# First FFN: sixteen pairs of up panels as seven half-size products of sums, and another order of the mixer's steps

## The chip, the cores and the metric

One Trainium2 chip, all 8 cores. Each core computes 64 of the 512 output rows (OWN) but carries the whole 512-row window (T) that these need, so all cores run the same program on differently shifted inputs and never exchange data. The metric is the device time in microseconds of the slowest core.

## What is computed

One layer of a decoder trunk in float32: a SwiGLU feed-forward block, a mixer with two branches, a second SwiGLU block and a last norm.

```
x = x + 1/2 * swiglu(rms_norm(x, g1), w_gate, w_up, w_down)     # d_model 1024, d_ff 2816
h = rms_norm(x, g2);  p = h @ w_in                              # 9320 columns, cut among all branches
A = mamba2(z, x|B|C, dt)        # depthwise conv of 4 taps, chunked scan, gated group norm
B = attention over the 128 keys that an indexer's top-k keeps    # 16 heads, ALiBi
x = x + W_o(sigmoid(g_A) * (A @ W_pA) + sigmoid(g_B) * (B @ W_pB))
x = x + 1/2 * swiglu(rms_norm(x, g3), ...);  out = rms_norm(x, g4)

def swiglu(x, w_gate, w_up, w_down):
    return (silu(x @ w_gate) * (x @ w_up)) @ w_down
```

## The kernel before, in words

**Panels.** All weights come as panels of 128 partitions by 1024 float32 (512 KB), each loaded by one DMA of SyncE (`load`, L557 to L570) into the next of a ring of `raw` slots. Up to the mixer there are four slots; more are opened as memory of earlier stages comes free (`RAW_SLOTS`). `STEPS` is the order of all work; each engine's queue is a loop over it, so that the order in which an engine issues is fixed by hand, and semaphores tie the engines together.

**Windowed steps** (`up1`, `down1`, `ki`, `key`, `B`, `x`) work on all 512 columns, to better than a single fp32r pass. ScalarE copies the panel into `wH` (rounded to fp32r, `split_hi`, L713), VectorE takes raw minus wH into `wL` (`split_lo`, L969), and TensorE makes three products of 512 columns for each of the 8 blocks of 128 rows: high by high, high by low, low by high (`window`, L1339 to L1351). Both splits run up to five panels ahead (`split_ahead`); the list `HOLD` names steps at which they do not. The activations are split in the same way (`aH`, `aL`).

**First FFN.** `up1` steps come in pairs, gate and up panel of 128 hidden channels, f = 0 to 21. VectorE takes each product out of PSUM with a multiplication by `rstd` (`evac`, L980, called by `hidden`, L985), ScalarE makes the SiLU (L775), GpSimd the product `hid` (L637), ScalarE its high part `hH` (L779), GpSimd its low part `hL` (L640). Then come 24 `down1` steps, three for each of the 8 output blocks, of 8, 7 and 7 hidden blocks; the first of each of these three waits for the low parts.

**Mixer, second FFN.** From `tok.0` on the order is the text `MIXER_ON`. Steps `own`, `att`, `ssm`, `out`, `up2`, `down2` work on the core's own 64 columns with float32 panels read straight from their slots (`own`, L1362 to L1371): a slot is free again when TensorE has used it. The slots for the attention's arrays open after `pv.3`; those of the last window (the memory of `aH` and `aL`) during and after `x.15`.

## Time and profile before

| | us |
|---|---|
| median of 3 runs | 754.0 (753.5 to 755.28) |
| the profiled execution | 754.09 |
| its span, first to last instruction, core 6 (slowest) | 752.2 |
| spans of the eight cores | 749.0 to 752.2 |
| TensorE busy | 730.9 (97%) |
| VectorE, ScalarE, GpSimd busy | 346.0, 268.0, 107.3 |

The profile covers one execution on the slowest core. About 1.9 us of the execution lie outside of the span. Busy times of TensorE come from modelled ends of matmuls that overlap one another: the distance between their starts is what one costs.

### The profile page before, as it was taken

The numbers are of one execution on the slowest core, as the hardware profiler recorded it, in microseconds if no ns is written. First come the engines' busy times: TensorE is split into PE (matmuls) and PEld (weight loads), VectorE is DVE, ScalarE is ACT, GpSimd is POOL, SyncE is SP. The second block draws the span as 40 slices with busy tenths as digits, with TensorE's granted clock in tenths as the row PEclk, the third lists the DMA queues.
The fourth block names the chain that finished last, engine by engine and source line by source line (L and its number), as shares of the span: only waits on it lengthen the run. The fifth ranks groups of instructions, "written<-read, shape, count | busy, mean of one in ns | idle before, by whom it ended". The sixth has DMA issues, their size and how long they took to land.

```text
span 752.2 us, 9854 instructions; the slowest of 8 cores (749.0 to 752.2 us)
## 1 busy us (share of the span) xinstructions
PE 730.9 (97%) x3943; PEld 547.9 (73%) x3943; DVE 346.0 (46%) x497; ACT 268.0 (36%) x372; POOL 107.3 (14%) x133
## 2 busy tenths in 40 slices
PE   8999999999999999999999999999999999889975
PEld 7788888888888888888887767787676776456543
DVE  4844343343343333334327769988657635321101
ACT  5632232232222222223233333747668625211002
POOL 2034222222222200000015000113012001100000
PEclk9999999999999999999999999999999999999999
DMA  8433322322322232232259744751934799999995
GB/s 237 155 112 93 112 85 85 111 85 86 110 86 80 101 97 97 87 105 74 97 185 322 225 163 136 227 169 36 318 122 141 211 317 312 310 347 303 343 342 160
DMA packets 36093, 127.55 MB, mean 170 GB/s; under 512 B 4224, under 2 KB 4544, under 8 KB 36048
## 3 DMA queue, kind: packets, MB, share of 16 engines
q1 hardware_dynamic: 35712, 126.80, 52.0%
q8 instruction: 32, 0.52, 0.3%
q0 software_dynamic: 192, 0.11, 0.1%
q14 instruction: 13, 0.11, 0.0%
q10 hardware_dynamic: 144, 0.02, 0.0%
HBM read 126.64 MB, written 0.26 MB: 169 GB/s over the span
## 4 chain that ended last, share of the span: by engine, by line
PE 87%; DMA 7%; DVE 3%; ACT 1%; issue 1%; SPq 0%; POOL 0%; DVEq 0%
PE bank L1345 21%; PE bank L1346 21%; PE bank L1347 21%; PE bank L1369 12%; DMA raw<-w 5%; DMA xT<-xT_in 2%; PE bank L1529 1%; PE bank L1453 1%; PE bank L1511 1%; PE bank L1552 1%; PE bank L1506 1%; PE bank L1358 1%; PE bank L1359 1%; PE bank L1360 1%; DVE yc L1012 1%
## 5 line engine op out<-in xcount | busy, mean ns | idle before, releaser
L1345 PE MATMUL bank<-aH,wH 128*128 128x512 f32 x520 | 209.0, 402 | 0.0
L1346 PE MATMUL bank<-aL,wH 128*128 128x512 f32 x520 | 206.1, 396 | 0.0
L1347 PE MATMUL bank<-aH,wL 128*128 128x512 f32 x520 | 206.1, 396 | 0.0
L977 DVE TENSOR_TENSOR wL<-raw,wH 128x1024 fp32r<-128x1024 f32 (+3 forms) x92 | 117.5, 1282 | 162.2 <-ACT wH L721 161.4
L1345 PEld LDWEIGHTS bank<-aH,wH 128*128 128x128 f32 x520 | 97.9, 188 | 27.6 <-issue 4.5
L1347 PEld LDWEIGHTS bank<-aH,wL 128*128 128x128 f32 x520 | 97.9, 188 | 23.8
L1346 PEld LDWEIGHTS bank<-aL,wH 128*128 128x128 f32 x520 | 98.0, 188 | 23.7 <-issue 0.7
L721 ACT ACTIVATE wH<-raw 128x1024 fp32r<-128x1024 f32 (+3 forms) x92 | 93.4, 1024 | 55.3 <-PE bank L1347 53.1
L1369 PE MATMUL bank<-raw,aS 128*64 128x256 f32 x704 | 82.9, 383 | 3.4 <-DMA raw<-w 3.3
L1369 PEld LDWEIGHTS bank<-raw,aS 128*64 128x64 f32 x704 | 48.8, 137 | 33.2 <-issue 9.0
L1346 PE MATMUL bank<-hL,wH 128*128 128x512 f32 x176 | 69.8, 396 | 0.0
L1345 PE MATMUL bank<-hH,wH 128*128 128x512 f32 x176 | 69.8, 396 | 0.0
L1347 PE MATMUL bank<-hH,wL 128*128 128x512 f32 x176 | 69.8, 396 | 0.0
L637 POOL TENSOR_TENSOR hid<-gate_a,up_s 128x512 f32<-128x512 f32 x22 | 28.4, 1292 | 179.2 <-DVE up_s L983 146.7
L779 ACT ACTIVATE hH<-hid 128x512 fp32r<-128x512 f32 x22 | 13.9, 632 | 110.5 <-POOL hid L637 110.5
L1345 PEld LDWEIGHTS bank<-hH,wH 128*128 128x128 f32 x176 | 33.2, 188 | 8.1
L1347 PEld LDWEIGHTS bank<-hH,wL 128*128 128x128 f32 x176 | 33.1, 188 | 8.1
L1346 PEld LDWEIGHTS bank<-hL,wH 128*128 128x128 f32 x176 | 33.1, 188 | 8.1
L775 ACT ACTIVATE gate_a<-gate_s 128x512 f32<-128x512 f32 x22 | 13.9, 632 | 54.4 <-DVE gate_s L983 54.4
L983 DVE TENSOR_TENSOR up_s<-bank,rstd 128x512 f32<-128x512 f32 x22 | 15.2, 691 | 37.9 <-PE bank L1347 37.9
L1012 DVE SCALAR_TENSOR_TENSOR yc<-xp,convc,yc 128x512 f32<-128x512 f32 x40 | 30.3, 758 | 2.6 <-ACT yc L888 1.8
L640 POOL TENSOR_TENSOR hL<-hid,hH 128x512 fp32r<-128x512 f32 x22 | 28.5, 1297 | 17.8 <-ACT hH L779 17.8
(255 smaller groups left out, 715.5 us busy)
## 6 DMA issues: line engine op xcount, KB each, us to landing
raw<-w SPq DMA_DIRECT2D x219, 512.0 KB, 7.8
raw<-w SPq DMA_DIRECT2D x16, 448.0 KB, 3.1
xT<-xT_in SPq DMA_DIRECT2D x4, 512.0 KB, 9.5
raw<-w SPq DMA_DIRECT2D x4, 256.0 KB, 7.8
raw<-w SPq DMA_DIRECT2D x2, 444.0 KB, 3.0
raw<-w SPq DMA_DIRECT2D x1, 296.0 KB, 2.5
outT<-xsk SPq DMA_DIRECT2D x2, 128.0 KB, 1.8
convc<-convc POOLq DMA_DIRECT2D x1, 60.0 KB, 2.5
```

What stands on the lines that cost most here:

```text
L637: gp.tensor_tensor(hid[:], gate_a[:], up_s[:], ALU.mult).then_inc(hid_done, 1)
L640: gp.tensor_tensor(hL[:, f], hid[:], hH[:, f].bitcast(F32), ALU.subtract).then_inc(hlo_done, 1)
L721: A(wH[SPLIT_OF[p]][:, 0:WIDTH[p]], raw[SLOT_OF[p]][:, 0:WIDTH[p]], ACT.Copy).then_inc(hi_done, 1)
L775: A(gate_a[:], gate_s[:], ACT.Silu).then_inc(silu_done, 1)
L779: A(hH[:, f], hid[:], ACT.Copy).then_inc(hhi_done, 1)
L977: V.tensor_tensor(wL[SPLIT_OF[p]][:, 0:WIDTH[p]], raw[SLOT_OF[p]][:, 0:WIDTH[p]], wH[SPLIT_OF[p]][:, 0:WIDTH[p]].bitcast(F32), ALU.subtrac ...
L983: return V.tensor_tensor(dst, out_of(step)[:, 0:cols.stop - cols.start], rstd[:, cols], ALU.mult)
L1012: chain.link(STT(y, xp[n % 2][:, k:k + T], convc[:, blk, k:k + 1], y, ALU.mult, ALU.add))
L1345: mm(out, h, rh(b), start=first and b == 0, stop=False)
L1346: mm(out, h, rl_(b), start=False, stop=False)
L1347: ins = mm(out, l, rh(b), start=False, stop=last and b == blocks - 1)
L1369: ins = mm(out[half * OWN:half * OWN + OWN, 0:UNIT // 2], acts[:, 2 * k + b], cols[:, b, :, half], start=k == 0 and b == 0, stop=k == k_la ...
```

## The change

The gate and up panels of pairs f = 6 to 21 (`PAIR0` = 6) are no longer two windowed steps. Seen together they are a 1024 by 256 matrix that meets 1024 by 512 activations. Both are cut in halves, and the four quarter results are made of seven products (in Winograd's form) instead of eight: of half the depth (4 blocks), 128 columns of weights or of sums and differences of weights, and 256 columns of activations or of sums and differences of these.

- **Activations.** Since the sums mix columns, the activations must be normalised first: VectorE makes `yn` (8 instructions of 128x512, steps up1 4 and 5), GpSimd four sums of 128x1024, ScalarE and VectorE the high and low parts of seven operands `t` of 128x1024 (steps up1 6 to 9).
- **Weights.** Each pair needs seven operands of 128x512: three are parts of the panels, four are sums (two on GpSimd, `sums_13`; two on VectorE, `sums_24`), and each is split into `opH` (ScalarE) and `opL` (VectorE). They lie in 13 places that go round. The operands of f + 1 are made in the turn of f.
- **Products.** Seven of 4 x 3 matmuls of 256 columns for each pair, over all eight PSUM banks; the seventh and fourth of a pair follow in the next pair's turn.
- **Results.** ScalarE copies products 1 and 5 to SBUF; VectorE makes c11, u2, u3, c12, c21 (one input in PSUM, 256 columns each), GpSimd `cross` and c22 (256 columns) and `hid`.
- **Hidden.** `hid` keeps all 22 blocks. Their high and low parts are made only at the end (in the turn of pair 21 and the first down steps), the low ones now on VectorE; TensorE waits for them block by block.
- **Mixer.** `MIXER_ON`, `ROUNDS` and `HOLD` are other lists of the same steps.

```diff
+PAIR0 = 6
+HALF = T // 2
...
-ROUNDS = [0, 0, 3, 3, 2, 2, 3, 1, 1, 0, 1, 0, 0, 0, 0, 0, 0, 0, 0, 0, 0, 0, 0, 0]
+ROUNDS = [0, 0, 3, 1, 2, 1, 3, 1, 2, 2, 1, 0, 0, 0, 0, 0, 0, 0, 0, 0, 0, 0, 0, 0]
...
-x.8 ptr.1 logit.3 state.1 pv.0 y.1
-x.9 logit.4 ptr.2 ptr.3 xtr.8
-x.10 xtr.9 csq.2 own.gs0.0 own.gs0.1 own.gs0.2 own.gs0.3 pv.1 logit.5 cb.2 ptr.4
-x.11 logit.6 btr.2 ptr.5 gss.1 logit.7 own.gs1.0 own.gs1.1 own.gs1.2 own.gs1.3
-B.3 pv.2 ptr.6 xtr.10 att.0.0 xtr.11 ptr.7
-C.3 turn.z3 pv.3 att.0.1 att.1.0 att.2.0 att.1.1
-x.12 state.2
-x.13 att.3.0 xtr.12 y.2 btr.3 att.2.1 att.3.1
-x.14 csq.3 ssm.0.1
-x.15 ssm.1.1 xtr.13 ssm.0.0 gss.2 ssm.2.1 xtr.14 cb.3 ssm.1.0 ssm.2.0 ssm.3.0 xtr.15 ssm.4.0 state.3 ssm.3.1 y.3 gss.3
...
+x.8 ptr.3 logit.5
+x.9
+x.10 own.gs0.0 own.gs0.1 own.gs0.2 own.gs0.3 own.gs1.0 own.gs1.1 own.gs1.2 own.gs1.3 pv.1 turn.z3 xtr.8 att.0.0 ptr.4
+btr.2 cb.2 gss.1
+x.11 logit.6 logit.7 ptr.5 att.0.1 pv.2
+B.3 ptr.6 ptr.7 xtr.9
+C.3 att.1.0 pv.3 att.2.0 xtr.10 xtr.11
...
+x.12 csq.3 state.2 att.3.0 att.1.1 y.2 att.2.1 btr.3 att.3.1
...
+x.15 ssm.0.0 xtr.12 ssm.1.0 gss.2 xtr.13 xtr.14 ssm.2.0 xtr.15 ssm.0.1 cb.3 ssm.3.0 state.3 y.3 ssm.1.1 ssm.4.0
...
+STEPS = [s for s in STEPS if s[0] != "up1" or s[1] < 2 * PAIR0]
+STEPS += [s for f in range(PAIR0, KF) for s in (("up1", 2 * f), ("up1", 2 * f + 1), ("pair", f))]
...
+PAIRED = {PANEL[("up1", j)] for j in range(2 * PAIR0, 2 * KF)}
+PAIR_ORDER = []
+for _f in range(PAIR0, KF):
+    _behind = [(7, _f - 1), (4, _f - 1)] if _f > PAIR0 else []
+    if _f < KF - 1:
+        PAIR_ORDER += [(1, _f), (2, _f)] + _behind[:1] + [(5, _f), (6, _f)] + _behind[1:] + [(3, _f)]
+    else:
+        PAIR_ORDER += [(1, _f), (2, _f)] + _behind[:1] + [(5, _f), (6, _f), (3, _f)] + _behind[1:] + [(7, _f), (4, _f)]
+PAIR_COUNT = {p: n + 1 for n, p in enumerate(PAIR_ORDER)}
+OPERAND_OF = {1: 0, 2: 1, 5: 2, 6: 3, 3: 4, 7: 5, 4: 6}
+PRODUCT_OF = {k: m for m, k in OPERAND_OF.items()}
+MADE = [0, 1, 2, 3, 6, 4, 5]
+OPERANDS, SPARE = 13, 5
...
+FILL = [0, 1, 2, 5, 3, 6, 4]
+_filled = [(_f, k) for _f in range(PAIR0, KF) for k in FILL]
+USED_BEFORE = {w: PAIR_ORDER[n - OPERANDS] if n >= OPERANDS else None for n, w in enumerate(_filled)}
...
+NORMAL = {4: range(KD // 2), 5: range(KD // 2, KD)}
+T_STAGES = {6: [("t", 1), ("t", 2)], 7: [("t", 3), ("t", 5)], 8: [("t", 6), ("t", 7)], 9: [(PAIR0, 0), (PAIR0, 1), ("t", 4)],
+            10: [(PAIR0, 2), (PAIR0, 3), (PAIR0, 4)], 11: [(PAIR0, 6), (PAIR0, 5)]}
...
+        hid = sb("hid", [KF, T])
+        place[0] = hL_at + PAIR0 * 4 * T
+        aH0, aL0 = sb("aH0", [KD, T], F32R), sb("aL0", [KD, T], F32R)
...
+                elif BEFORE[p] in PAIRED:
+
+                    sp.wait_ge(op_lo, max(LOW_COUNT[(BEFORE[p] // 2, k)] for k in (5, 6)))
...
+            def sums_13(f):
+
+                wait_raw(pool, f, 0)
+                wait_raw(pool, f, 1)
+                gate, up = raw_of(f, 0), raw_of(f, 1)
+                wait_operand(pool, f, 2)
+                gp.tensor_tensor(opF[operand(f, 2)][:], up[:, 0:UNIT], up[:, UNIT:], ALU.add).then_inc(pool_sums, 1)
+                wait_operand(pool, f, 5)
+                gp.tensor_tensor(opF[operand(f, 5)][:], gate[:, 0:UNIT], up[:, 0:UNIT], ALU.subtract)\
+                    .then_inc(pool_sums, 1)
+
+            def c22(f):
+                pool.wait_ge(pair_read, READ_COUNT[("u3", f)])
+                pool.wait_ge(copied, COPY_COUNT[("fifth", f)])
+                pool.wait_ge(hid_done, f)
+                gp.tensor_tensor(up_s[:, HALF:], u3[:], fifth[:], ALU.add).then_inc(mixed, 1)
+
+            def cross_sum(f):
+                pool.wait_ge(pair_read, READ_COUNT[("u2", f)])
+                pool.wait_ge(copied, COPY_COUNT[("fifth", f)])
+                if f > PAIR0:
+                    pool.wait_ge(pair_read, READ_COUNT[("c12", f - 1)])
+                gp.tensor_tensor(cross[:], u2[:], fifth[:], ALU.add).then_inc(mixed, 1)
+
+            def pair_hidden(f):
+                pool.wait_ge(silu_done, f + 1)
+                pool.wait_ge(mixed, MIXED_COUNT[("c22", f)])
+                pool.wait_ge(pair_read, READ_COUNT[("c21", f)])
+                gp.tensor_tensor(hid[:, f], gate_a[:], up_s[:], ALU.mult).then_inc(hid_done, 1)
...
+                if step == ("up1", 5):
+
+                    pool.wait_ge(yn_made, KD)
+                    t = {m: tF[m][:] for m in (4, 5, 6, 7)}
+                    gp.tensor_tensor(t[5], y_block(yn, "y12"), y_block(yn, 1), ALU.subtract).then_inc(pool_sums, 1)
+                    pool.wait_ge(pool_sums, 1)
+                    gp.tensor_tensor(t[6], y_block(yn, 3), t[5], ALU.subtract).then_inc(pool_sums, 1)
+                    pool.wait_ge(pool_sums, 2)
+                    gp.tensor_tensor(t[4], y_block(yn, 2), t[6], ALU.subtract).then_inc(pool_sums, 1)
+                    gp.tensor_tensor(t[7], y_block(yn, 3), y_block(yn, "y12"), ALU.subtract).then_inc(pool_sums, 1)
+                if step == ("up1", 9):
+                    sums_13(PAIR0)
+                if kind == "pair":
+                    f = step[1]
+                    if f < PAIRS_LAST:
+                        sums_13(f + 1)
+                    if f > PAIR0:
+                        c22(f - 1)
+                    cross_sum(f)
+                    if f > PAIR0:
+                        pair_hidden(f - 1)
+                if step == ("down1", 0):
+                    c22(PAIRS_LAST)
+                    pair_hidden(PAIRS_LAST)
...
+                act.wait_ge(pair_done, PAIR_COUNT[(1, PAIRS_LAST) if f < 2 * SPARE else (5, PAIRS_LAST)])
+                A(hH[:, f], hid[:, f], ACT.Copy).then_inc(hhi_done, 1)
...
+            def high_operand(f, k):
+                q = operand(f, k)
+                if k in (0, 1, 6):
+                    wait_raw(act, f, k == 6)
+                    wait_operand(act, f, k)
+                    src = raw_of(f, k == 6)[:, UNIT:] if k else raw_of(f, 0)[:, 0:UNIT]
+                else:
+                    act.wait_ge(pool_sums if k in (2, 5) else s24_done, 2 * (f - PAIR0) + (1 if k in (2, 3) else 2) + (4 if k in (2, 5) else 0))
+                    src = opF[q][:]
+                A(opH[q][:], src, ACT.Copy).then_inc(op_hi, 1)
+
+            def copy_first(f):
+                act.wait_ge(pair_done, PAIR_COUNT[(1, f)])
+                if f > PAIR0:
+                    act.wait_ge(pair_read, READ_COUNT[("u2", f - 1)])
+                A(first[:], region_of(1, f), ACT.Copy).then_inc(copied, 1)
...
+            def copy_fifth(f):
+                act.wait_ge(pair_done, PAIR_COUNT[(5, f)])
+                if f > PAIR0:
+                    act.wait_ge(mixed, MIXED_COUNT[("cross", f - 1)])
+                    act.wait_ge(mixed, MIXED_COUNT[("c22", f - 1)])
+                A(fifth[:], region_of(5, f), ACT.Copy).then_inc(copied, 1)
...
+                elif kind == "pair":
+                    f = step[1]
+                    if f < PAIRS_LAST:
+                        if f == PAIR0:
+                            copy_first(f)
+                        high_operand(f + 1, 0)
+                        high_operand(f + 1, 1)
+                        if f > PAIR0:
+                            silu_pair(f - 1)
+                            copy_first(f)
+                        else:
+                            copy_fifth(f)
+                        high_operand(f + 1, 2)
+                        high_operand(f + 1, 3)
+                        if f > PAIR0:
+                            copy_fifth(f)
+                        for k in (6, 4, 5):
+                            high_operand(f + 1, k)
+                    else:
+                        silu_pair(f - 1)
+                        copy_first(f)
+                        high_hidden(0)
+                        high_hidden(1)
+                        split_hi(2 * KF + 1)
+                        copy_fifth(f)
+                        for b in range(2, 9):
+                            high_hidden(b)
+                        split_hi(2 * KF + 2)
+                elif kind == "down1" and step[1] < 3:
+
+                    if step[1] == 0:
+                        for b in range(9, 12):
+                            high_hidden(b)
+                        silu_pair(PAIRS_LAST)
+                        for b in range(12, 15):
+                            high_hidden(b)
+                        split_hi(2 * KF + 3)
+                        for b in range(15, KF - 1):
+                            high_hidden(b)
+                    elif step[1] == 1:
+                        high_hidden(KF - 1)
+                        split_hi(2 * KF + 4)
...
+            def low_hidden(f):
+                dve.wait_ge(hhi_done, f + 1)
+                V.tensor_tensor(hL[:, f], hid[:, f], hH[:, f].bitcast(F32), ALU.subtract).then_inc(hlo_done, 1)
+
+            def low_operand(f, k):
+                q = operand(f, k)
+                dve.wait_ge(op_hi, HIGH_COUNT[(f, k)])
+                if k in (0, 1, 6):
+                    src = raw_of(f, k == 6)[:, UNIT:] if k else raw_of(f, 0)[:, 0:UNIT]
+                else:
+                    src = opF[q][:]
+                V.tensor_tensor(opL[q][:], src, opH[q][:].bitcast(F32), ALU.subtract).then_inc(op_lo, 1)
...
+                V.tensor_tensor(s2, s1, gate[:, 0:UNIT], ALU.subtract).then_inc(s24_done, 1)
+                wait_operand(dve, f, 4)
+                dve.wait_ge(s24_done, 2 * (f - PAIR0) + 1)
+                V.tensor_tensor(s4, gate[:, UNIT:], s2, ALU.subtract).then_inc(s24_done, 1)
...
+                V.tensor_tensor(gate_s[:, 0:HALF], region_of(2, f), first[:], ALU.add).then_inc(pair_read, 1)
...
+                    if step[1] == SUMS:
+                        sums_24(PAIR0)
+                    for which, k in T_STAGES.get(step[1], []):
+                        low_t(k) if which == "t" else low_operand(which, k)
+                elif kind == "pair":
+                    f = step[1]
+                    if f > PAIR0:
+                        c12(f - 1)
+                    if f < PAIRS_LAST:
+                        low_operand(f + 1, 0)
+                        low_operand(f + 1, 1)
+                        c11(f)
+                        sums_24(f + 1)
+                        if f > PAIR0:
+                            sum_u3(f - 1)
+                        low_operand(f + 1, 2)
+                        low_operand(f + 1, 3)
+                        sum_u2(f)
+                        low_operand(f + 1, 6)
+                        if f > PAIR0:
+                            c21(f - 1)
+                        low_operand(f + 1, 4)
+                        low_operand(f + 1, 5)
+                    else:
+                        c11(f)
+                        low_hidden(0)
+                        sum_u3(f - 1)
+                        low_hidden(1)
+                        split_lo(2 * KF + 1)
+                        sum_u2(f)
+                        low_hidden(2)
+                        c12(f)
+                        c21(f - 1)
+                        for b in range(3, 8):
+                            low_hidden(b)
+                        split_lo(2 * KF + 2)
+                elif kind == "down1" and step[1] < 3:
+
+                    if step[1] == 0:
+                        for b in range(8, 12):
+                            low_hidden(b)
+                        sum_u3(PAIRS_LAST)
+                        low_hidden(12)
+                        c21(PAIRS_LAST)
+                        for b in range(13, 15):
+                            low_hidden(b)
+                        split_lo(2 * KF + 3)
+                        for b in range(15, KF - 1):
+                            low_hidden(b)
+                    elif step[1] == 1:
+                        low_hidden(KF - 1)
+                        split_lo(2 * KF + 4)
...
+            def pair_product(m, f):
+
+                out, owner = region_of(m, f), OWNER[(m, f, "pair")]
+                if owner is not None:
+                    for s, count in left(owner):
+                        pe.wait_ge(s, count)
+                k = OPERAND_OF[m]
+                pe.wait_ge(op_lo, LOW_COUNT[(f, k)])
+                if f == PAIR0:
+                    pe.wait_ge(op_lo, LOW_COUNT[("t", m)])
+                h, l = opH[operand(f, k)], opL[operand(f, k)]
+                for b in range(KD // 2):
+                    cols = slice(b * P, (b + 1) * P)
+                    mm(out, h[:, cols], tH[m][:, b], start=b == 0, stop=False)
+                    mm(out, h[:, cols], tL[m][:, b], start=False, stop=False)
+                    ins = mm(out, l[:, cols], tH[m][:, b], start=False, stop=b == KD // 2 - 1)
+                    if m == 3 and b == 0:
+
+                        ins.then_inc(panel_done, 2)
+                ins.then_inc(pair_done, 1)
+
...
+                if step == ("down1", 1):
+                    pair_product(4, PAIRS_LAST)
...
-                    if n == 0:
-                        pe.wait_ge(hlo_done, b0 + THIRDS[e])
-                    window(step, lambda b: hH[:, b0 + b], lambda b: hL[:, b0 + b], THIRDS[e], first=e == 0, last=e == 2)
+                    window(step, lambda b: hH[:, b0 + b], lambda b: hL[:, b0 + b], THIRDS[e], first=e == 0, last=e == 2,
+                           hidden=b0 if n == 0 else None)
```

## Rows read from the trace of the kernel before

**Rows 1.** The page's busy times, share of the span and instructions.
```profile
PE 730.9 (97%) x3943; PEld 547.9 (73%) x3943; DVE 346.0 (46%) x497; ACT 268.0 (36%) x372; POOL 107.3 (14%) x133
```
**Rows 2.** Engines by stretch: from:to, length, busy (instructions), clock, DMA share, GB/s.
```profile
20.00:262.00 242.00, 242.00 (x1033) 194.25 (x1032) 98.34 (x97) 75.35 (x97) 58.64 (x49) 1.00 0.30 99
262.00:385.00 123.00, 123.00 (x531) 99.11 (x530) 41.87 (x46) 32.23 (x40) 1.86 (x4) 1.00 0.28 94
385.00:634.00 249.00, 248.16 (x1486) 181.07 (x1486) 174.25 (x291) 131.21 (x185) 36.25 (x39) 1.00 0.66 209
634.00:740.00 106.00, 93.35 (x759) 53.81 (x761) 20.48 (x47) 16.45 (x30) 4.71 (x6) 0.98 0.98 320
```
**Rows 3.** What TensorE waited for, whole span: us in total, times, longest.
```profile
PE bank L1369 <- DMA raw<-w: 6.6, 12, 1.0
```
**Rows 4.** TensorE in order of time, three 512-column matmuls: start, duration.
```profile
434.22 0.40 PE L1345 MATMUL bank<-aH,wH 128*128 128x512 f32 x1
434.45 0.40 PE L1346 MATMUL bank<-aL,wH 128*128 128x512 f32 x1
434.69 0.39 PE L1347 MATMUL bank<-aH,wL 128*128 128x512 f32 x1
```
**Rows 5.** The same view, token steps, 296 columns.
```profile
385.59 0.30 PE L1360 MATMUL bank<-wL,aH 128*128 128x296 f32 x1
385.73 0.30 PE L1358 MATMUL bank<-wH,aH 128*128 128x296 f32 x1
385.86 0.30 PE L1359 MATMUL bank<-wH,aL 128*128 128x296 f32 x1
```
**Rows 6.** Groups by form: busy us, mean ns, idle before: narrow matmuls.
```profile
L1369 PE MATMUL bank<-raw,aS 128*64 128x256 f32 x704 | 82.9, 383 | 3.4 <-DMA raw<-w 3.3
L1453 PE MATMUL bank<-aS,raw 128*128 128x67 f32 x64 | 7.7, 273 | 0.0
```
**Rows 7.** Groups by form: VectorE, ScalarE and GpSimd operations like those of the change.
```profile
L1096 DVE TENSOR_TENSOR wL<-raw,wH 128x512 fp32r<-128x512 f32 x2 | 1.4, 688 | 0.6 <-ACT wH L795 0.6
L1253 DVE TENSOR_TENSOR yv<-bank,xsk 128x256 f32<-128x256 f32 x4 | 1.7, 422 | 8.7 <-PE bank L1541 8.7
L779 ACT ACTIVATE hH<-hid 128x512 fp32r<-128x512 f32 x22 | 13.9, 632 | 110.5 <-POOL hid L637 110.5
L769 ACT ACTIVATE tm<-bank 128x256 f32<-128x256 f32 x4 | 1.5, 384 | 12.4 <-PE bank L1369 12.4
L721 ACT ACTIVATE wH<-raw 128x1024 fp32r<-128x1024 f32 x73 | 75.7, 1046 | 2.2 <-PE bank L1360 2.2
L637 POOL TENSOR_TENSOR hid<-gate_a,up_s 128x512 f32<-128x512 f32 x22 | 28.4, 1292 | 179.2 <-DVE up_s L983 146.7 <-ACT gate_a L775 28.0 <-issue 4.5
L703 POOL TENSOR_TENSOR xsk<-xsk,gains 128x256 f32<-128x256 f32 x2 | 1.2, 613 | 95.6 <-ACT squares L959 95.6
```
**Rows 8.** VectorE in order of time: start, duration.
```profile
35.13 0.69 DVE L983 TENSOR_TENSOR gate_s<-bank,rstd 128x512 f32<-128x512 f32 x1
38.64 1.23 DVE L977 TENSOR_TENSOR wL<-raw,wH 128x1024 fp32r<-128x1024 f32 x1 [2.82 <-ACT wH L721]
39.78 0.68 DVE L983 TENSOR_TENSOR up_s<-bank,rstd 128x512 f32<-128x512 f32 x1
...
43.55 1.54 DVE L977 TENSOR_TENSOR wL<-raw,wH 128x1024 fp32r<-128x1024 f32 x1 [3.08 <-ACT wH L721]
...
516.22 1.53 DVE L1012 SCALAR_TENSOR_TENSOR yc<-xp,convc,yc 128x512 f32<-128x512 f32 x2
517.78 1.66 DVE L1013 SCALAR_TENSOR_TENSOR yc<-xp,convc,yc 128x512 f32<-128x512 f32 x1
```
**Rows 9.** GpSimd in order of time, beside rows 8.
```profile
35.18 1.29 POOL L637 TENSOR_TENSOR hid<-gate_a,up_s 128x512 f32<-128x512 f32 x1 [27.97 <-ACT gate_a L775]
...
42.70 1.29 POOL L640 TENSOR_TENSOR hL<-hid,hH 128x512 fp32r<-128x512 f32 x1 [0.81 <-ACT hH L779]
...
517.06 1.84 POOL L689 TENSOR_TENSOR M<-M,cbm 128x512 f32<-128x512 f32 x1 [3.97 <-ACT M L746]
```

299 lines of the change are left out of this document (233 added, 66 removed).

## The prediction

> **What bounds the kernel now.** I read the busy shares first [rows 1]: TensorE 97%, VectorE 46%. Then the stretches [rows 2]: from 20 to 634 us TensorE is never idle for more than a microsecond in all, at a granted clock of 1.00, while the DMA share is 0.30 in the first FFN. So in that stage only TensorE's own work counts, and the first FFN is a prefix: what it gains or loses moves all that follows. From 634 to 740 us it is otherwise: the DMA share is 0.98 at 320 GB/s, and TensorE has 12.7 us idle there [rows 2], of which 6.6 in the whole span are booked to panels that had not landed [rows 3]. This tail ends with the last panel plus some 10 us.
>
> **Matmuls.** A 512-column matmul starts every 0.2345 us [rows 4]: a panel of 24 takes 5.62 us (0.234 each), a pair 11.25, the sixteen 179.9. Nothing in this trace has 128 weight columns and 256 fp32r columns. The nearest row is the 296-column matmul, one per 0.1365 us [rows 5], 0.46 ns a column, so 118.5 ns for 256. On one side stands the float32 pass of 256 columns with a 64-column load, 82.9 us / 704 = 118 ns [rows 6]; on the other the matmul of 67 columns with a full load, 7.7 / 64 = 120 ns [rows 6]: a load is hidden down to about there. I take 118.5: 12 matmuls make a product of 1.42 us, 84 a pair of 9.95 us. If TensorE alone counted, the pairs would take 159.2 us in place of 179.9: **-20.7 us**.
>
> **VectorE and GpSimd.** In a turn VectorE now has nine 512-wide operations with both inputs in SBUF (seven low parts, two sums) at 0.69 us, and five 256-wide ones from PSUM at 0.42 [rows 7]: 8.3 us recorded, against 4.0 in the pair before. GpSimd has three of 1.29 (two sums, `hid`) and two of 256 columns, 0.61 by the nearest row and at most half of 1.29 [rows 7]: 5.1 us. ScalarE has seven high parts and a SiLU at 0.63 and two copies at 0.38 [rows 7], 5.8 us. Each alone is below 9.95. But VectorE and GpSimd don't run side by side. A split of 1024 takes 1.23 us alone and 1.54 when it starts 0.44 us before the end of a GpSimd operation; that one isn't stretched [rows 8, 9]. The other way, GpSimd's operation of 517.06 took 1.84 in place of 1.29 because a two-input operation of VectorE held until 517.75, and the next of VectorE, issued at 517.78, took 1.66 in place of 0.77: it waited for GpSimd's end at 518.90 [rows 8, 9]. So they take turns, and only some 0.14 us at the start of each waiting operation is hidden. An operation with an input in PSUM is free of it: `gate_s` at 35.13 took 0.69 wholly beside GpSimd's 35.18 [rows 8, 9]. The Trainium skill has this as a rule against such a change (SBUF — State Buffer, "Who interferes with whom"): a VectorE instruction with two SBUF inputs and a GpSimd instruction that reads SBUF exclude each other for the whole instruction. The trace agrees, with the numbers just given.
>
> What a turn costs, then, when both always have work: nine VectorE operations at 0.69 - 0.14 = 0.55 (4.95), three of GpSimd at 1.15 (3.45), two at 0.49 (0.98): 9.4 us in which the way to SBUF is taken. To it come three PSUM operations that nothing covers (c11, u3, u2: GpSimd has nothing to do then; a start overlaps the end before by 0.09, as at 39.78 [rows 8], which leaves 0.33 each): 1.0. Where VectorE follows itself, 0.61 instead of 0.55, and s4 waits for s2: 0.3. Last, `lo6` waits for its high part, which stands in ScalarE's queue behind `copy_fifth`, and that waits for GpSimd's c22, which waits for u3: by the order of starts 0.2 to 0.4. **T = 10.9 to 11.2; I take 11.2**, as every operation also carries two to five waits. Lower end 10.5 (the uncovered ones partly covered, no wait for `copy_fifth`), upper end 12.0 (below). Against TensorE's 9.95 this is the bound, and it is what a pair cost before (11.25).
>
> **The whole first FFN**, from the end of up panel 11. (1) Preparation: from the end of panel 5 on, VectorE has 4 normalisations (0.77 each [rows 8], 3.1), three splits (3.7), seven low `t` (1.23 each, 8.6) and nine operations for pair 6 (5.4), GpSimd four sums of 1024 (2.4 each, an estimate by twice 1.29 less one start, 9.7) and six others (7.7). Taking turns that is 38.2, less some 2.5 of hidden starts, plus about 2.6 of the six evacuations that lie uncovered: 38.3 us after panel 5. TensorE's six panels take 33.7: VectorE is 4.7 late. Pair 6's own operands are there in time. (2) The turn of pair 6 lacks three PSUM operations and two of GpSimd: 9.3, to 14.0. (3) Thirteen turns T until the operands of pair 20 are whole, and 1.7 to the first of pair 21: 15.7 + 13T. TensorE catches up with VectorE on the way and waits for it. With T = 11.2, pair 21 starts at 161.3; TensorE alone would be there at 146.4. (4) From there before: 8 products (11.4), down1.0, the late product, down1.1 and down1.2 (5.6, 1.4, 4.9, 4.9) would give 28.2 without a wait. But VectorE is still 9.7 us into the last operands; only then come c12, ScalarE's SiLU, copy, two high parts and the first split of a down panel (0.6, 0.4, 1.2, 1.0), and the low split (1.2): down1.0 starts at 14.5 in place of 11.4. Low parts of 22 hidden blocks (0.61 each, were GpSimd's) and four splits then go through VectorE in 20 us beside c22 and `hid`: another 3 us. So 34.2. The sum is 15.7 + 145.6 + 34.2 = 195.5. Before: 179.9 + 5.6 + 4.9 + 4.9 = 195.3. **First FFN: +0.2 us**; each 0.1 us of T is worth 1.3 us.
>
> Costed at nothing: DMA (share 0.30 [rows 2]; a slot is now free when the last low operand is made, a turn before it is wanted; if the panels came late, each would cost up to its 1.6 us); the removed evacuations and low parts of GpSimd (they lay beside TensorE); eight PSUM banks in place of four (each is read at least 2 us before its next product while VectorE lags under 8 us).
>
> **Mixer.** Up to `pv.3` TensorE has the same steps but for two `att` panels more (8 x 0.118 = 0.95 each [rows 6]) and two transpositions of 4 passes less (about 0.12 a pass [rows 6]): +0.9 us. From `pv.3`, where five slots open, the DMA runs full to the end, and it then has two panels less before it: 2 x 0.52 MB / 320 GB/s = 3.3 us. So **-2.4 us**. Between 385 and 634 us there is no idle time of TensorE to win [rows 2]; own steps are bundled more (z2, z3 and ga1 before B.2), top-k rounds end in the same step x.10. Bound: -5 (the DMA starts earlier) to +5 (12 ready panels more or less at x.15).
>
> **Sum.** 754.1 (profiled; the median is 754.0) + 0.2 - 2.4 = **752 us**.
>
> **The rivals.** *TensorE bound:* the turns cost GpSimd and VectorE less than I sum. With T = 10.5 it is 752 - 13 x 0.7 = 743; at T below 9.95 TensorE sets the pace and the sum is 754.1 - 20.7 - 2.4 + 1 (down1's start) = 732. For it: each engine's own sum is under 9.95, and idle periods of the lock may fall where I put uncovered operations. Against it: rows 8 and 9, where no overlap of the two is seen. *Slower, by the tie at the end of a turn:* `cross` on GpSimd and `lo6` on VectorE become ready within 0.02 us by my order of starts. If `cross` wins each time, `lo6` waits 0.4 us more; with 0.05 more for each operation's waits T is 11.6 to 12.0, and the time 757 to 762. It decides from T = 11.4. *The product is no cheaper:* if something other than columns set the pace and 256 of them cost as much as 512, a pair would take 84 x 0.2345 = 19.7 us and the kernel 754 + 16 x 8.4 = 889. Rows 5 and 6 speak against it, with full loads 0.137 and 0.12 apart.
>
> **How the numbers follow.** Forecast with T 10.9 to 11.5 and a mixer of -5 to +2: 747 to 757, chance 0.50, of it 0.25 below 752.5, 0.15 within, 0.10 above. Faster rival (T below 10.9) 0.25, 732 to 747. Slower rival 0.23, above 757. No cheaper product 0.02. A measurement tells about 0.2%, 1.5 us. Faster 0.50, same 0.15, slower 0.35. The range leaves out the ends of both rivals: 736 to 761.
>
> **What would show it.** Distance from one first product of a pair to the next in the middle of the stage: 11.2 (9.95 if TensorE is the bound, 11.6 and more if the tie is lost). VectorE busy near 100% there, its 512-wide low parts at a mean well over 0.69, those from PSUM at 0.42; TensorE waiting for `opL`, about 0 in the first pairs and 1.2 us a turn in the last. Matmuls of 256 columns 0.1185 apart. Down1.0 starting some 3 us after the last product. The DMA share near 1 from `pv.3` on. Wrong would be the whole if VectorE's low parts stay at 0.69 beside GpSimd.

## The result, and the profile after

| | before | changed |
|---|---|---|
| device time, median (lowest to highest) | 754.46 us (753.5 to 755.28) | 761.0 us (759.48 to 762.27) |
| ratio, 95% interval | | 1.0081 (1.0066 to 1.0097) |
| profiled execution, its own time | 754.1 us | 759.74 us |
| mean span of the eight cores | 750.6 us | 755.9 us |

The changed kernel is slower by 0.8%, where 752 us had been forecast. The medians here and below are of all runs, but a ratio leaves out disturbed ones, of which one of the changed kernel took 827 us: between the medians the loss is 6.5 us, by the ratio it is 6.1. On the chip where it was timed again (e12) the kernel before takes 757 us and the changed kernel 761.35, a ratio of 1.0051 (1.0039 to 1.0063); there it is slower too.

Where it went is read off in the order of the prediction. First the page's shares, which answer to [rows 1], and its two groups of the new stage:

```profile
PE 718.1 (95%) x4519; PEld 567.7 (75%) x4519; DVE 492.0 (65%) x694; ACT 313.1 (41%) x491; POOL 183.3 (24%) x179
...
L1775 PE MATMUL bank<-tH,opH 128*128 128x256 f32 x448 | 128.1, 286 | 15.2 <-DVE opL L1284 14.7
```

TensorE is busy for 12.8 us less than before and yet the span is longer. The stretches of [rows 2] say where (from:to, length, then busy time of TensorE, its loads, VectorE, ScalarE and GpSimd, clock, DMA share, GB/s; core 7):

```profile
20.00:262.00 242.00, 224.55 (x1586) 207.34 (x1585) 227.81 (x269) 108.71 (x195) 130.65 (x92) 1.00 0.28 92
262.00:385.00 123.00, 120.64 (x518) 96.12 (x518) 57.72 (x71) 42.16 (x59) 5.39 (x4) 1.00 0.32 98
385.00:634.00 249.00, 248.75 (x1496) 184.67 (x1495) 173.42 (x291) 131.70 (x185) 36.67 (x41) 1.00 0.67 208
634.00:740.00 106.00, 93.70 (x729) 55.94 (x727) 20.33 (x45) 15.26 (x28) 4.72 (x6) 0.92 0.98 323
```

From 20 to 262 us VectorE went from 98 to 228 us and GpSimd from 59 to 131, and TensorE, which was never idle there, is idle for 17.5 us. What it waits for most (whole span; us, times, longest); the kernel before waited for nothing of this kind in the first FFN, and 6.6 us for panels in its tail [rows 3]:

```profile
PE bank L1775 <- DVE opL L1284: 14.7, 14, 1.4
PE bank L1807 <- DVE gsil L1710: 4.5, 4, 2.2
PE bank L1955 <- ACT yc L927: 3.1, 1, 3.1
PE bank L1754 <- DVE hL L1275: 2.4, 4, 0.7
PE bank L1754 <- ACT fifth L998: 2.2, 1, 2.2
```

The matmuls themselves came out as costed: one of 256 columns every 0.118 us, answering to [rows 4 and 5] (start, duration):

```profile
98.31 0.28 PE L1775 MATMUL bank<-tH,opH 128*128 128x256 f32 x1
98.42 0.28 PE L1776 MATMUL bank<-tL,opH 128*128 128x256 f32 x1
98.54 0.28 PE L1777 MATMUL bank<-tH,opL 128*128 128x256 f32 x1
98.66 0.28 PE L1775 MATMUL bank<-tH,opH 128*128 128x256 f32 x1
```

The turn is the distance between two first products that waited for `opL`:

```profile
200.80 0.36 PE L1775 MATMUL bank<-tH,opH 128*128 128x256 f32 x1 [1.07 <-DVE opL L1284]
212.32 0.36 PE L1775 MATMUL bank<-tH,opH 128*128 128x256 f32 x1 [1.06 <-DVE opL L1284]
```

So **T = 11.53 us**, the same between all waiting pairs from 120 to 247 us, against 11.25 for a pair before. VectorE in the end of one such turn, and GpSimd beside it (start, duration, idle before and releaser):

```profile
206.07 0.41 DVE L1310 TENSOR_TENSOR u<-bank,first 128x256 f32<-128x256 f32 x1
206.66 1.19 DVE L1284 TENSOR_TENSOR opL<-raw,opH 128x512 fp32r<-128x512 f32 x1 [0.17 <-ACT opH L985]
207.77 0.41 DVE L1330 TENSOR_TENSOR up_s<-bank,u 128x256 f32<-128x256 f32 x1
208.10 2.38 DVE L1284 TENSOR_TENSOR opL<-opF,opH 128x512 fp32r<-128x512 f32 x2
210.41 0.41 DVE L1324 TENSOR_TENSOR gate_s<-bank,cross 128x256 f32<-128x256 f32 x1
210.74 3.12 DVE L1284 TENSOR_TENSOR opL<-raw,opH 128x512 fp32r<-128x512 f32 x2
```
```profile
204.49 1.11 POOL L776 TENSOR_TENSOR up_s<-u,fifth 128x256 f32<-128x256 f32 x1 [2.69 <-DVE u L1318]
206.56 0.73 POOL L783 TENSOR_TENSOR cross<-u,fifth 128x256 f32<-128x256 f32 x1 [0.96 <-DVE u L1310]
208.35 1.58 POOL L789 TENSOR_TENSOR hid<-gate_a,up_s 128x512 f32<-128x512 f32 x1 [1.05 <-DVE up_s L1330]
209.89 1.73 POOL L767 TENSOR_TENSOR opF<-raw 128x512 f32<-128x512 f32 x1
```

The low part of operand 6, `lo6`, is the operation at 206.66; around it stand `u2` (206.07), `c21` (207.77) and `c12` (210.41). VectorE is never idle here but for the 0.17 us booked to `opH`. Two low parts from SBUF take 3.12 us where they would take 1.28, and operations with an input in PSUM keep their 0.41. At 206.56 `cross` starts 0.10 us ahead of `lo6` (206.66), which then takes 1.19 us in place of 0.69: the tie of the prediction's second rival, and `cross` won it.

The milestones, core 7 (us), with those of the kernels that follow:

| | first `down1.0` matmul | first `tok.0` | last x.15 matmul | span |
|---|---|---|---|---|
| before | 258.4 | 382.1 | 632.1 | 751.0 |
| changed | 261.8 | 390.3 | 635.8 | 758.0 |
| new order alone (e2) | 258.7 | 382.4 | 627.9 | 746.4 |
| changed, operand 6 first (e3) | 252.9 | 381.5 | 627.0 | 746.1 |
| and weight sums on VectorE (e7) | 243.7 | 372.3 | 617.8 | 740.0 |
| and `hid` on VectorE (e9) | 237.7 | 365.6 | 611.0 | 733.6 |

### The profile page after: what moved, and what is told of

Read it like the earlier page. It is cut to its first block, busy times and chain, and to the rows that moved or that the text cites. A ratio compares the mean times of both kernels' runs of the same rounds, so it can differ in the third digit from the quotient of the medians.

```text
span 758.0 us, 11659 instructions; the slowest of 8 cores (753.3 to 758.0 us)
## 1 busy us (share of the span) xinstructions
PE 718.1 (95%) x4519; PEld 567.7 (75%) x4519; DVE 492.0 (65%) x694; ACT 313.1 (41%) x491; POOL 183.3 (24%) x179
## 4 chain that ended last, share of the span: by engine, by line
PE 60%; DVE 3%; ACT 1%; issue 1%; DVEq 0%; ACTq 0%
PE bank L1807 17%; PE bank L1754 11%; PE bank L1755 11%; PE bank L1756 11%; PE bank L1973 2%; PE bank L1996 1%; PE bank L1955 1%; PE bank L1897 1%; DVE hL L1275 1%; PE bank L1796 1%; PE bank L1950 1%; PE bank L1798 1%; PE bank L1797 1%; PE bank L2001 1%; PE bank L1965 1%
## 5 line engine op out<-in xcount | busy, mean ns | idle before, releaser
L1775 PE MATMUL bank<-tH,opH 128*128 128x256 f32 x448 | 128.1, 286 | 15.2 <-DVE opL L1284 14.7
L1776 PE MATMUL bank<-tL,opH 128*128 128x256 f32 x448 | 126.0, 281 | 0.0
L1777 PE MATMUL bank<-tH,opL 128*128 128x256 f32 x448 | 125.9, 281 | 0.0
L1754 PE MATMUL bank<-aH,wH 128*128 128x512 f32 x264 | 106.6, 404 | 0.0
L1756 PE MATMUL bank<-aH,wL 128*128 128x512 f32 x264 | 104.7, 396 | 0.0
L1755 PE MATMUL bank<-aL,wH 128*128 128x512 f32 x264 | 104.6, 396 | 0.0
L1775 PEld LDWEIGHTS bank<-tH,opH 128*128 128x128 f32 x448 | 84.7, 189 | 20.4 <-issue 19.6
L1776 PEld LDWEIGHTS bank<-tL,opH 128*128 128x128 f32 x448 | 84.9, 189 | 0.1
L1777 PEld LDWEIGHTS bank<-tH,opL 128*128 128x128 f32 x448 | 84.8, 189 | 0.0
L1284 DVE TENSOR_TENSOR opL<-opF,opH 128x512 fp32r<-128x512 f32 x64 | 66.7, 1083 | 0.0
L1755 PEld LDWEIGHTS bank<-aL,wH 128*128 128x128 f32 x264 | 49.8, 189 | 11.6 <-issue 0.2
```

The costliest lines, as they stand in the source:

```text
L1284: V.tensor_tensor(opL[q][:], src, opH[q][:].bitcast(F32), ALU.subtract).then_inc(op_lo, 1)
L1754: mm(out, h, rh(b), start=first and b == 0, stop=False)
L1755: mm(out, h, rl_(b), start=False, stop=False)
L1756: ins = mm(out, l, rh(b), start=False, stop=last and b == blocks - 1)
L1775: mm(out, h[:, cols], tH[m][:, b], start=b == 0, stop=False)
L1776: mm(out, h[:, cols], tL[m][:, b], start=False, stop=False)
```

## The experiments

The theory: VectorE and GpSimd take turns at the SBUF, a turn is the sum of their exclusive times plus what nothing covers, and this sum lies above TensorE's. Its rivals: the mixer's order makes the loss; VectorE alone is full; the tie has no part in it. Runs e1 to e4 were timed on a chip where the kernel before takes 754.5 us, the others on two chips where it takes 757 (e9 and e10 on one, the rest on the other). Ratios are to the kernel before, timed beside on the same chip.

**e1: the pairs with the old order of the mixer.** The lists `MIXER_ON`, `HOLD`, `ROUNDS` and `LAST_CONV, LAST_SILU` are those of the kernel before.

```diff
-x.15 ssm.0.0 xtr.12 ssm.1.0 gss.2 xtr.13 xtr.14 ssm.2.0 xtr.15 ssm.0.1 cb.3 ...
+x.15 ssm.1.1 xtr.13 ssm.0.0 gss.2 ssm.2.1 xtr.14 cb.3 ssm.1.0 ssm.2.0 ...
```

> The changed kernel with the mixer's four lists (order, rounds, hold, last convolution) of the kernel before; only the sixteen pairs differ from before. Theory (the pairs cost, the order is nearly neutral): the first token step starts about 7 us later than before, as in the changed kernel, and nothing after it moves; 761 to 762 us, a ratio to before of 1.009 to 1.010. Rival (the new order is what makes the kernel slower, by its tail): the ratio is below 1.003.

Measured 762.52 us, ratio 1.0098 (1.0084 to 1.0112). TensorE's waits for `opL` are 14.7 us as in the changed kernel. The pairs cost the whole loss and a little more: +7.4 us. The rival "the order makes the loss" falls.

**e2: the new order with the old first FFN.** The same four lists, the other way round.

```diff
-x.15 ssm.1.1 xtr.13 ssm.0.0 gss.2 ssm.2.1 xtr.14 cb.3 ssm.1.0 ssm.2.0 ...
+x.15 ssm.0.0 xtr.12 ssm.1.0 gss.2 xtr.13 xtr.14 ssm.2.0 xtr.15 ssm.0.1 cb.3 ...
```

> The kernel before with the mixer's four lists of the changed kernel, no pairs. By the two traces of core 7 the stretch from the first token step to the end of x.15 is 4.4 us shorter and the rest 3.2 longer: 753.3 us, ratio 0.998. My prediction had 2.4 us less: 752.1, ratio 0.997. Rival (the order is what costs): over 757, ratio above 1.004.

Measured 752.93 us, ratio 0.9976 (0.9967 to 0.9985): -1.8 us by the ratio. As means of the eight cores, the last matmul of x.15 starts at 628.6 us in place of 632.7, and from there to the end of the span it takes 119.5 us in place of 117.9. The two effects, +7.4 and -1.8, make 5.6, near the 6.1 measured together.

**e3: the high part of operand 6 ahead of the copy of the fifth product.** ScalarE's two steps change places, so `lo6` need not wait behind `copy_fifth`.

```diff
+                        high_operand(f + 1, 6)
                         if f > PAIR0:
                             copy_fifth(f)
-                        for k in (6, 4, 5):
+                        for k in (4, 5):
                             high_operand(f + 1, k)
```

> The changed kernel, where ScalarE makes the high part of operand 6 before it copies product 5, so that VectorE's low part of operand 6 can start at once after u2, ahead of GpSimd's cross sum. Theory (the two engines exclude each other and a turn is the sum of what they do in turn, with 0.4 us lost at this tie): a turn falls from 11.53 to about 11.1 us, 13 or 14 turns give 5.5 us back: 755.5, ratio to before 1.001. Rival (a turn is set by something else, TensorE's waits are only where it shows): no change, 761.

Measured 752.15 us, ratio 0.9961 (0.9948 to 0.9974), 8.9 us less than the changed kernel and more than the 5.5 expected. The turn is 10.99 us, expected about 11.1 (first products at 183.61, 194.60, 205.58, 216.57, 227.56) and TensorE's waits for `opL` are halved:

```profile
PE bank L1776 <- DVE opL L1285: 7.6, 13, 1.2
```

Thirteen turns by 0.54 are 7.0 us, and the mean span of the eight cores is 7.8 us shorter. The same end of a turn, VectorE and then GpSimd:

```profile
199.87 0.41 DVE L1311 TENSOR_TENSOR u<-bank,first 128x256 f32<-128x256 f32 x1
200.21 0.68 DVE L1285 TENSOR_TENSOR opL<-raw,opH 128x512 fp32r<-128x512 f32 x1
200.81 0.41 DVE L1331 TENSOR_TENSOR up_s<-bank,u 128x256 f32<-128x256 f32 x1
201.14 2.59 DVE L1285 TENSOR_TENSOR opL<-opF,opH 128x512 fp32r<-128x512 f32 x2
```
```profile
200.36 1.12 POOL L783 TENSOR_TENSOR cross<-u,fifth 128x256 f32<-128x256 f32 x1 [0.96 <-DVE u L1311]
```

`lo6` now follows at once, wins, and is unstretched. `cross` waits for its end and does its own work beside `c21` (200.81), which reads PSUM and does not mind.

**e4: GpSimd's two weight sums as operations that only write.** Each becomes two memsets of 0.53 us; the sums themselves are left out, so the results mean nothing.

```diff
-                gp.tensor_tensor(opF[operand(f, 2)][:], up[:, 0:UNIT], up[:, UNIT:], ALU.add).then_inc(pool_sums, 1)
+                chain.link(gp.memset(opF[operand(f, 2)][:], 0.5))
+                gp.memset(opF[operand(f, 2)][:], 0.5).then_inc(pool_sums, 1)
```

> The changed kernel, where GpSimd's two weight sums of each pair (512 columns, two inputs in SBUF, 1.29 us) are two chained memsets of the same place each (about 1.1 us): GpSimd stays as busy but reads nothing. The sums of weights are left out, so the outputs mean nothing. Theory (what costs is that both engines read SBUF): VectorE's low parts after them are no longer stretched, a turn has 2.3 us less of exclusive time, so TensorE becomes the bound at 9.95 us a turn; the 14.7 us of waiting for low operands go and some 5 us at the first down step: 741 to 744. Rival (any GpSimd operation shuts VectorE out): a turn of 11.1 us, 755. Rival (contention isn't the cause): 761.

Measured 732.07 us, ratio 0.9705 (0.9678 to 0.9732). There is no wait for `opL` left, and `down1.0` starts 24.6 us earlier. This is 9 us or more below the 741 to 744 expected, which had counted the 14.7 us booked to `opL` and 5 at the first down step; but a turn of 11.53 lies 1.69 above TensorE's own 9.84 (e9), and only 1.07 of it is booked as a wait. VectorE beside GpSimd:

```profile
185.87 2.38 DVE L1285 TENSOR_TENSOR opL<-opF,opH 128x512 fp32r<-128x512 f32 x2
188.17 0.41 DVE L1325 TENSOR_TENSOR gate_s<-bank,cross 128x256 f32<-128x256 f32 x1
188.51 1.28 DVE L1285 TENSOR_TENSOR opL<-raw,opH 128x512 fp32r<-128x512 f32 x2
```
```profile
186.12 1.58 POOL L790 TENSOR_TENSOR hid<-gate_a,up_s 128x512 f32<-128x512 f32 x1 [1.05 <-DVE up_s L1331]
187.65 0.52 POOL L767 MEMSET opF<- 128x512 f32 x1
188.22 0.53 POOL L768 MEMSET opF<- 128x512 f32 x1
188.69 0.53 POOL L770 MEMSET opF<- 128x512 f32 x1
189.28 0.53 POOL L771 MEMSET opF<- 128x512 f32 x1
```

The pair of low parts at 188.51 takes 1.28 us with memsets beside it all along, where it took 3.12 beside the sums; the one at 185.87, beside `hid`, is still stretched. It is GpSimd's reading of SBUF that shuts VectorE out. Without the two sums VectorE's turn is 9.68 us until it has caught up, and TensorE sets the pace. So two sums cost a turn 1.85 us, not twice 1.15: part of the first lies beside `c12`, which reads PSUM.

**e5: the last SiLU of the state branch earlier.** In the changed kernel TensorE waits 3.1 us for `yc` behind x.15, and the granted clock reads 0.68 from 640 to 650 us and 0.80 from 650 to 660 on core 7.

```diff
-LAST_CONV, LAST_SILU = steps_of("ssm.0.0 ssm.2.0")
+LAST_CONV, LAST_SILU = steps_of("ssm.0.0 ssm.1.0")
-x.15 ssm.0.0 xtr.12 ssm.1.0 gss.2 xtr.13 xtr.14 ssm.2.0 xtr.15 ssm.0.1 cb.3 ssm.3.0 state.3 y.3 ssm.1.1 ssm.4.0
+x.15 ssm.0.0 xtr.12 ssm.1.0 gss.2 xtr.13 xtr.14 ssm.2.0 ssm.0.1 ssm.1.1 xtr.15 cb.3 ssm.3.0 state.3 y.3 ssm.4.0
```

> The changed kernel (pairs and new mixer order) with one more edit to the order behind x.15: the last SiLU of the state branch (ScalarE's gate product needs a table load) is now made at ssm.1.0 instead of ssm.2.0 and ssm.1.1 stands ahead of the last cb, so that more TensorE work lies between x.15 and the step that needs it. In the changed kernel TensorE waits 3.1 us there for ScalarE's result (yc) and the granted clock reads 0.68 and 0.80 in the 20 us behind. Theory 'the wait and the clock behind it are what the new order costs in its tail': the 3.1 us wait goes, the end comes 3 to 4 us earlier, 757 to 758 us against 761.0. Rival 'from there on the panels' transfers set the end': the wait goes, but waits for raw panels take its place, 760 to 761.5. In either case the first FFN stays as it is: TensorE's 14.7 us of waits for opL.

Measured 760.26 us, ratio 1.0045 (1.0033 to 1.0057), to be set beside the 1.0051 of the changed kernel (e12) at the same time of the kernel before: no difference. The wait for `yc` is gone, and one for panels stands in its place (core 7; the first line shows that the first FFN is as it was):

```profile
PE bank L1775 <- DVE opL L1284: 14.7, 14, 1.4
PE bank L1807 <- DMA raw<-w: 5.0, 8, 1.1
```

The rival holds: behind x.15 the panels' transfers set the end, and a wait of 3 us on TensorE lies beside them. The lower clock does not follow from the wait each time: in the changed kernel all eight cores wait 3.1 us for `yc`, and core 5 reads 1.00 from 640 to 660 us.

**e6: e3 with the edit of e5.**

```diff
+                        high_operand(f + 1, 6)
...
+LAST_CONV, LAST_SILU = steps_of("ssm.0.0 ssm.1.0")
```

> The kernel e3_high6_first (ScalarE makes the high part of operand 6 ahead of the copy of the fifth product) with the tail edit of e5_tail_silu_earlier. It measured 752.15 us without it. If the two effects are independent, it gives what e5 gives against the changed kernel: 748 to 749.5 us by the first theory, 751.5 to 752.5 by the rival (transfers set the end). If the tail's wait only grows because the work ahead of it ends earlier (panels are then late), no change either.

Measured 753.87 us, ratio 0.9966 (0.9949 to 0.9983), against 0.9961 for e3 on another chip: no gain that can be told. The pair without such a doubt is e7 and e8, below.

**e7: e3 with the two weight sums on VectorE.** The first two lines are of GpSimd's queue, the others of VectorE's.

```diff
-                if f < PAIRS_LAST:
-                    sums_13(f + 1)
...
                         c11(f)
+                        sums_13(f + 1)
                         sums_24(f + 1)
```

> e3_high6_first with the two sums of raw panels (512 columns, float32) moved from GpSimd, where each takes 1.73 us in the running stage, to VectorE, ahead of its own sums. Theory 'VectorE and GpSimd exclude each other on two-input operations, and a turn is the sum of both engines' exclusive times': the two sums cost 0.61 us each on VectorE against 1.15 on GpSimd, so the shared sum falls by 1.1 us a turn and stands near the 9.95 us of TensorE: turn 10.0 to 10.1 against 10.99, 13 turns, about -12 us, 740 us. Rival 'the two engines only slow each other in part, and VectorE by itself is the bound': VectorE gets 1.2 us more a turn, turn 11.5 to 12, 758 to 765 us. TensorE's waits for opL tell them apart: under 2 us in all, or over 14.

Measured 742.75 us, ratio 0.9808 (0.9793 to 0.9822). Two operations more on an engine that was already 99% busy, and `down1.0` starts 9.2 us earlier than in e3. The time is 11.1 us under that of e6, on the same chip. The rival "VectorE by itself is full" falls: its time was waiting, not work. The size is nearly as expected, the turn is not: VectorE's `c11` comes every 10.33 us (188.38, 198.71, 209.03), not every 10.0 to 10.1. The two sums cost 1.2 us on VectorE, and their going from GpSimd gives 1.85 back, as in e4: from `c12` to `c11` VectorE takes 3.38 us in the changed kernel (210.41 to 213.79) and 1.53 here (186.85 to 188.38). TensorE could do the turn in 9.84 (e9), and yet no wait for `opL` is booked; e9 shows by comparison where it is.

**e8: e7 with the edit of e5.** Its other line, the order behind x.15, is as there.

```diff
+LAST_CONV, LAST_SILU = steps_of("ssm.0.0 ssm.1.0")
```

> e7_high6_sums_on_vector with the tail edit of e5_tail_silu_earlier. If both theories hold: 736 to 738 us, faster than both kernels. By the rivals, the time of e7 within 1 us.

Measured 742.16 us, ratio 0.9801 (0.9786 to 0.9815): the time of e7 within 0.6 us on the same chip, as the rival has it.

**e9: e7 with `hid` on VectorE too.**

```diff
...
                             c21(f - 1)
+                            pair_hidden(f - 1)
...
```

> e7_high6_sums_on_vector with the product hid (512 columns, both inputs in SBUF) moved from GpSimd to VectorE too, right behind c21. In e7 VectorE is 98 to 99% busy and its turn is 10.33 us; hid on GpSimd takes 1.74 us and stretches two low parts from 1.29 to 2.59 us together. Theory 'exclusive times add': minus 1.3, plus 0.60 for hid on VectorE: VectorE's turn 9.65, under TensorE's 9.95, so TensorE sets the pace: down1.0 starts near 238 us in place of 243.7, and the time is 5 to 6 us less than that of e7, ratio to the kernel before about 0.973. Rival 'VectorE's own queue is the bound and one more operation only lengthens it': turn 10.9, about 7 us more than e7, ratio 0.990.

Measured 735.61 us, ratio 0.9710 (0.9695 to 0.9724), 7.4 us less than e7 by the ratios (0.0098 of 757; 5 to 6 were expected) and faster than both kernels: 21.5 us under the kernel before. Its turn is 9.84 us (`c11` at 184.41, 194.26, 204.10). `down1.0` starts at 237.7 us. Twenty microseconds of e7 and of e9 (from:to, length, TensorE, loads, VectorE, ScalarE, GpSimd, clock, DMA share, GB/s):

```profile
180.00:200.00 20.00, 19.99 (x165) 19.48 (x164) 19.79 (x32) 9.93 (x20) 7.86 (x6) 1.00 0.28 95
```
```profile
180.00:200.00 20.00, 20.00 (x171) 20.00 (x170) 19.52 (x35) 10.62 (x22) 4.71 (x5) 1.00 0.32 106
```

Both read as TensorE fully busy, but e7 has 165 matmuls and e9 171: one per 0.121 and per 0.117 us. In e7 TensorE waits twice in a turn: first matmuls of a product at 182.15 and 188.00 come 0.25 and 0.19 us behind the one before, in place of 0.12. That is less than a matmul's recorded time (0.28), so no idle time shows, and the wait is seen only in the starts and the count.

**e10: `cross` held until `lo6` is made.** ScalarE's order is that of the changed kernel.

```diff
+                if f < PAIRS_LAST:
+                    pool.wait_ge(op_lo, LOW_COUNT[(f + 1, 6)])
                 gp.tensor_tensor(cross[:], u2[:], fifth[:], ALU.add).then_inc(mixed, 1)
```

> The changed kernel with one wait more and nothing else: GpSimd's sum cross (the second and fifth product, 256 columns) waits until VectorE has made the low part of operand 6, so that in each turn the tie is decided the other way, with ScalarE's order untouched. In the changed kernel cross starts 0.1 us ahead of that low part and stretches it to 1.19 us; the turn is 11.53 us. Theory 'the lost tie costs part of the turn': the low part takes 0.68 us, cross then lies partly beside c21, which reads PSUM, and 0.2 to 0.4 us a turn go: turn 11.15 to 11.35, over 13 turns 3 to 5 us, 756 to 758.5 us against 761.0. Rival 'the exclusive time is only moved': cross stretches the next low parts instead, turn 11.5, 760 to 762 us. Rival 'the wait delays GpSimd's chain to hid': turn over 11.6, 763 us or more.

Measured 761.24 us, ratio 1.0053 (1.0044 to 1.0062): no change to e12's 1.0051, and the turn is 11.55 us. The expected 756 to 758.5 us missed; the rival that the exclusive time is only moved holds. VectorE, then GpSimd:

```profile
207.62 0.69 DVE L1286 TENSOR_TENSOR opL<-raw,opH 128x512 fp32r<-128x512 f32 x1 [0.17 <-ACT opH L987]
208.23 0.42 DVE L1332 TENSOR_TENSOR up_s<-bank,u 128x256 f32<-128x256 f32 x1
208.56 2.92 DVE L1286 TENSOR_TENSOR opL<-opF,opH 128x512 fp32r<-128x512 f32 x2
```
```profile
208.48 0.75 POOL L785 TENSOR_TENSOR cross<-u,fifth 128x256 f32<-128x256 f32 x1 [1.91 <-DVE opL L1286]
209.19 1.75 POOL L791 TENSOR_TENSOR hid<-gate_a,up_s 128x512 f32<-128x512 f32 x1
```

`lo6` is short, but the semaphore releases `cross` only 0.25 us after `c21` has begun. So `cross` is not beside `c21` but in front of the next low part, which it stretches by as much as it had stretched `lo6`. Winning the tie is not enough: what counts is that the exclusive time of `cross` falls under an operation that reads PSUM. That led to e11.

**e11: `cross` a little later.** It waits for the high part of operand 6, then for a memset of 32 columns (0.12 us, which reads nothing).

```diff
+                if f < PAIRS_LAST:
+                    pool.wait_ge(op_hi, HIGH_COUNT[(f + 1, 6)])
+                    chain.link(gp.memset(cross[:, 0:32], 0.0))
                 gp.tensor_tensor(cross[:], u2[:], fifth[:], ALU.add).then_inc(mixed, 1)
```

> The changed kernel, with GpSimd's sum cross held only until ScalarE has made the high part of operand 6 and GpSimd has set 32 columns of cross to zero, which moves cross behind the start of the low part of operand 6 by some 0.1 to 0.2 us (in e10_cross_after_low6 it came 0.25 us after that low part's end, too late to lie beside c21, and the turn was 11.55 us). Theory 'the turn is longer by 0.3 us because cross, when it wins the tie, is beside nothing that reads PSUM': now cross waits for the end of the low part and its own time falls beside c21, which reads PSUM; the low part takes 0.68, the wait for its high part (0.25 us between starts) stays: turn 10.99 + 0.25 = 11.24 us, 13 turns x 0.29 = 3.8 us, ratio to the changed kernel 0.995. Rival 'only ScalarE's later high part matters, and the order of the two is indifferent': turn 11.5, no change. If the added operation is slower than thought (over 0.6 us), it is as e10.

Measured 757.38 us, ratio 1.0004 (0.9994 to 1.0013), on the chip of e12: 4.0 us less by the medians, 3.6 by the ratios; 1.0004 / 1.0051 = 0.9953, expected 0.995. First products on core 2 at 187.51, 198.77, 210.02, 221.27, 232.50: the turn is 11.25 us, expected 11.24. GpSimd on core 2, and VectorE beside it:

```profile
204.73 0.12 POOL L785 MEMSET cross<- 128x32 f32 x1 [1.16 <-ACT opH L988]
204.93 0.97 POOL L786 TENSOR_TENSOR cross<-u,fifth 128x256 f32<-128x256 f32 x1
```
```profile
204.62 0.69 DVE L1287 TENSOR_TENSOR opL<-raw,opH 128x512 fp32r<-128x512 f32 x1 [0.17 <-ACT opH L988]
205.23 0.42 DVE L1333 TENSOR_TENSOR up_s<-bank,u 128x256 f32<-128x256 f32 x1
205.56 2.60 DVE L1287 TENSOR_TENSOR opL<-opF,opH 128x512 fp32r<-128x512 f32 x2
```

GpSimd has one operation and one wait more, and the kernel is faster. The four kernels, as distances between VectorE's starts (us):

| | `u2` to `lo6` | `lo6` to `c21` | `c21` to `c12` | rest | turn |
|---|---|---|---|---|---|
| changed | 0.59 | 1.11 | 2.64 | 7.19 | 11.53 |
| e10 | 0.58 | 0.61 | 3.17 | 7.19 | 11.55 |
| e11 | 0.58 | 0.61 | 2.86 | 7.20 | 11.25 |
| e3 | 0.34 | 0.60 | 2.85 | 7.20 | 10.99 |

The rest of the turn is the same in all. Of the 0.54 us between the changed kernel and e3, 0.28 is the place of `cross`, and 0.26 the wait of `lo6` for ScalarE.

**e12: the changed kernel again**, with no edit, beside e11.

> The changed kernel itself, unaltered, beside e11_cross_little_later on the same chip. The kernel before measured 754.5 us where the changed kernel was first timed and 757 us where e5 to e10 were, so a ratio between kernels of different calls can be off by what the chips differ in. If the chips differ by one factor, the ratio is 1.008 again, and e5's and e10's 1.0045 and 1.0053 are gains of 2 to 2.7 us. If chips differ in how the tail runs, it is 1.005 to 1.006 here, and e5 and e10 gained nothing. The turn stays at 11.53 us in either case.

Measured 761.35 us, ratio 1.0051 (1.0039 to 1.0063). The changed kernel takes what it took at first (761.0), the kernel before 2.5 us more. So the second expectation of the two holds: ratios of different chips can differ by 0.003, and e5 and e10 had gained nothing (e10 ran on a third chip, but its turn of 11.55 says the same). Why, of these two, only the kernel before is slower there wasn't tried. `cross` starts 0.08 to 0.10 us ahead of `lo6` on all eight cores here.

## Why the prediction was wrong

It said 752 us and faster; the kernel is slower, at the upper end of the range (736 to 761 us) and inside the slower rival's 757 to 762. That rival had the event right, but its time came out with some luck: T at 11.53, under its 11.6 to 12.0, takes the sum from 752 to 756.3 only, and the rest comes from terms that it did not name. Step by step:

- **Matmuls: right.** 118.5 ns were taken, 0.117 to 0.118 measured, so that a pair is 9.84 us of TensorE (9.95 taken; the row of 296 columns gives 118.0, so the 0.5 more is a slip of 0.04 us a pair). e9 and e4 show what TensorE alone would give: 2.9% less time.
- **VectorE and GpSimd exclude each other: right**, and the step that bears everything. It is borne out by the stretched low parts (3.12 for 1.28), the unstretched ones from PSUM (0.41), and above all e7 and e9, where work moved to the fuller engine makes the kernel faster. The Trainium skill states it (SBUF — State Buffer, "Who interferes with whom") for GpSimd instructions that read SBUF, and says that one that only writes does not contend; the trace agrees with both, the second by e4's memsets at 1.28 us beside them.
- **The turn, T = 11.2: this is the step that failed.** It measured 11.53, 0.33 more, by 13 turns 4.3 us of the loss. The sum of exclusive times was right: with `cross` where the prediction's order of starts had it, and the wait of `lo6` kept, e11 measures 11.25. What was wrong was the outcome of the tie. The prediction saw `cross` and `lo6` ready within 0.02 us, priced the loss at 0.4 us (0.28 measured), and forecast the other outcome; `cross` is ahead by 0.09 to 0.10 us in every turn. A release that depends on a chain of three engines was resolved to a hundredth of a microsecond with terms good to a tenth, and the side that it fell on was taken as the likelier without a reason from the rows.
- **The rest of the first FFN: mis-sized, +2.8 us.** With T at 11.53 the formula 15.7 + 13T + 34.2 gives 199.8. Measured on core 7 it is 7.3 more than the 195.3 of before, 202.6 (`tok.0` is 8.2 later, but the first product of pair 6 was 0.9 late already). Pair 21 starts 1.9 us later than the formula has it: the operands of pair 7 are whole 16.9 us after the first product of pair 6, not 14.0, and of the thirteen turns the first takes 10.4. In the preparation VectorE stands idle twice for 1.65 us until ScalarE has made a high part of `t` (before its operations at 54.27 and 71.32), which the sum had not; that this makes the difference wasn't tried. `down1.0` follows after 14.9 us, not 14.5; from there to `tok.0` it takes 128.5 us where it took 123.7, 4.8 more against 4.3 forecast.
- **Costed at nothing: right.** The DMA share is 0.28 in the first FFN, and TensorE waits for no panel there. The 2.2 us before `down1.0` are booked to ScalarE's copy of the fifth product out of its bank, but that copy had ended at 261.11. What ends last is VectorE's low part of the down panel, at 261.69, as the prediction had it; beside GpSimd's c22 it took 1.75 us where 1.2 was taken, which is about the 0.4 us above:

```profile
259.94 1.75 DVE L1256 TENSOR_TENSOR wL<-raw,wH 128x1024 fp32r<-128x1024 f32 x1
260.72 0.39 ACT L998 ACTIVATE fifth<-bank 128x256 f32<-128x256 f32 x1 [0.89 <-POOL up_s L776]
261.79 0.47 PE L1754 MATMUL bank<-hH,wH 128*128 128x512 f32 x1 [2.21 <-ACT fifth L998]
```

- **The mixer, -2.4 us: near, by other parts.** e2 measures -1.8 us. Forecast was +0.9 on TensorE and -3.3 in the tail. Measured, x.15 ends 4.1 us earlier (means of eight cores), and the tail is 1.6 us longer. `ssm.0.1`, 8 matmuls of 0.118, and the transpositions `xtr.12` now stand behind x.15, which are part of the 4.1; the rest wasn't separated. That transfers set the end is right: e5 and e8 take a wait out of the tail, and the time stays.

The sum with the measured terms: 752 + 4.3 + 2.8 + 0.6 (mixer) + 0.4 (754.46 for 754.1) = 760.1 us, against 760.6 by the ratio and 761.0 by the median.

The chances: faster by over 0.2% had 0.50, slower 0.35. From T = 11.2 the likeliest case had 0.3 us a turn to go before the kernel would be slower by 0.2%, and the single unsure event in it was priced at 0.4.

## What to carry to other kernels

Before moving work from a full TensorE to VectorE and GpSimd, add the times of their two-input SBUF operations as on one engine, and leave out only those that read PSUM or only write; in this stage that sum, not either engine's share, was the bound. If it is over the budget, put the work on VectorE, where such a sum of 512 columns costs 0.61 us; on GpSimd it cost the turn 0.92 (half of the 1.85 of e4), though part of it lay beside an operation that reads PSUM. With three operations moved and one step of ScalarE ahead (e9) the change that cost 0.8% gives 2.9%. Where a forecast hangs on which of two operations starts first, and the order of starts gives less than a tenth of a microsecond between them, take both outcomes at even chance, or change the order of one queue so that the tie is gone, as e3 does with two lines.

## What the runs showed of the hardware that was not expected

- GpSimd starts on a result of VectorE later than VectorE starts its own next operation: 0.25 us later in e10 (`c21` at 208.23, `cross` at 208.48), 0.15 in e3 (`lo6` at 200.21, `cross` at 200.36). In e10 that is long enough to miss an operation of 0.41 us that should have covered it.
- TensorE can lose 3.5% of a stretch without any idle time in the profile: 165 matmuls in 20 us in e7 against 171 in e9, both at 20.0 us busy.
- In the changed kernel the granted clock of core 7 fell to 0.68 (640 to 650 us) behind a wait of 3.1 us at the end of the x steps, between the levels of 1.2 and 2.4 GHz as a mean of the stretch. The wait alone does not decide it: all eight cores have it, seven read 0.66 to 0.83 there and core 5 reads 1.00; in e12, with the same kernel and wait, four read 0.69 to 0.83 and four 1.00. Without the wait (e5) all eight read 1.00, and the time is the same, as the transfers set the end.
